# Down slabs rounded and split inside a phase's last pair, four down blocks ahead of its last product, and six old-style tiles at the head of each FFN in place of five

**Profile.** How to read it: one execution, slowest core, us unless ns; L and a number is a source line. 1 busy time by engine, 2 the same in 40 slices (tenths; PEclk the granted TensorE clock), 3 DMA queues, 4 the chain that set the end, 5 groups by cost and what they waited for, 6 DMA issues and landing times.

```text
span 3606.1 us, 49977 instructions
## 1 busy us (share of the span) xinstructions
PE 3515.3 (97%) x19400; PEld 2950.5 (82%) x19400; DVE 2311.9 (64%) x4317; ACT 1692.5 (47%) x3259; POOL 0.2 (0%) x4
## 2 busy tenths in 40 slices
PE   9998999999999999999999999999999999999999
PEld 7898878877888987898888877888977677788887
DVE  6576656556785767576665566775766786666643
ACT  5354454554353545444555543553545443444432
POOL 0000000000000000000000000000000000000000
PEclk9999999999999999999999999999999999999999
DMA  3334331112323332323320112232323222233332
GB/s 129 100 103 138 114 93 34 45 48 68 97 85 103 94 114 67 106 90 116 88 71 27 48 59 85 94 102 80 118 64 106 66 65 88 74 94 94 94 94 70
DMA packets 170628, 308.52 MB, mean 86 GB/s; under 512 B 19030, under 2 KB 23287, under 8 KB 170392
## 3 DMA queue, kind: packets, MB, share of 16 engines
q1 hardware_dynamic: 169624, 304.54, 27.5%
q10 hardware_dynamic: 768, 0.79, 0.1%
HBM read 300.27 MB, written 4.72 MB: 85 GB/s over the span
## 4 chain that ended last, share of the span: by engine, by line
PE 90%; DVE 5%; ACT 3%; issue 1%; DMA 0%; SPq 0%; DVEq 0%; ACTq 0%
PE bank L2464 20%; PE bank L2473 20%; PE bank L2465 20%; PE bank L2499 6%; PE bank L2502 6%; PE bank L2501 6%; PE bank L2452 2%; PE bank L2447 1%; PE bank L2542 1%; PE bank L2635 1%; DVE w_lo L3209 1%; PE bank L2645 1%; PE bank L2510 1%; PE bank L2562 0%; DVE page_r L3262 0%
## 5 line engine op out<-in xcount | busy, mean ns | idle before, releaser
L2464 PE MATMUL bank<-page_r,w_hi 128*128 128x512 f32 (+1 forms) x3382 | 1363.5, 403 | 38.3 <-DVE w_lo L3209 31.0
L2473 PE MATMUL bank<-page_r,w_lo 128*128 128x512 f32 (+1 forms) x3382 | 1338.6, 396 | 0.0
L2465 PE MATMUL bank<-page_r,w_hi 128*128 128x512 f32 (+1 forms) x3382 | 1328.6, 393 | 0.0
L2464 PEld LDWEIGHTS bank<-page_r,w_hi 128*128 128x128 f32 x3382 | 640.9, 189 | 196.8 <-DVE w_lo L3209 35.1
L2787 ACT ACTIVATE w_hi<-raw 128x512 fp32r<-128x512 f32 x848 | 522.0, 626 | 593.5 <-PE bank L2473 588.9
L2473 PEld LDWEIGHTS bank<-page_r,w_lo 128*128 128x128 f32 x3382 | 639.9, 189 | 143.5
L2465 PEld LDWEIGHTS bank<-page_r,w_hi 128*128 128x128 f32 x3382 | 641.0, 190 | 140.1 <-issue 3.6
L3209 DVE TENSOR_TENSOR w_lo<-raw,w_hi 128x512 fp32r<-128x512 f32 x848 | 561.2, 685 | 130.8 <-ACT w_hi L2787 130.3
L2499 PE MATMUL bank<-page_r,w_hi 128*128 128x256 f32 x1904 | 539.1, 283 | 18.4 <-DVE w_lo L3241 12.1
L2502 PE MATMUL bank<-page_r,w_lo 128*128 128x256 f32 x1904 | 537.5, 282 | 0.0
L2501 PE MATMUL bank<-page_r,w_hi 128*128 128x256 f32 x1904 | 537.4, 282 | 0.0
(11 more groups left out here) (322 smaller groups left out, 3471.0 us busy)
## 6 DMA issues: line engine op xcount, KB each, us to landing
raw<-weights SPq DMA_DIRECT2D x848, 256.0 KB, 2.6
raw<-pairs SPq DMA_DIRECT2D x272, 256.0 KB, 2.7
page_f<-x_t SPq DMA_DIRECT2D x8, 256.0 KB, 5.3
bias_rows<-page_f SPq DMA_DIRECT2D x8, 256.0 KB, 2.0
page_f<-bias_rows SPq DMA_DIRECT2D x8, 256.0 KB, 2.7
out_t<-page_f SPq DMA_DIRECT2D x12, 128.0 KB, 1.8
cst<-consts SPq DMA_DIRECT2D x4, 272.0 KB, 5.2
page_f<-mem_t SPq DMA_DIRECT2D x8, 128.0 KB, 5.1
```

The costliest lines, as they stand in the source:

```text
L2464: self.e.matmul(o, hi, X.hi[kt], start=first, stop=False)
L2465: self.e.matmul(o, hi, X.lo[kt], start=False, stop=False)
L2473: last = self.e.matmul(o, lo, X.hi[kt], start=False, stop=final)
```

**Timings so far.**

| what | value |
|---|---|
| median time | 3606.04 us |
| profiled execution, its time and span | 3607.97 us, 3606.1 us |
| PE busy | 3515.3 us (97%) |
| VectorE busy | 2311.9 us (64%) |
| ScalarE busy | 1692.5 us (47%) |
| mean granted TensorE clock | 0.991 |
| PE idle in 9 us at the eight phase ends (near 124, 300, 1122, 1298, 1489, 1667, 2425, 2600 us) | 3.09, 3.08, 3.09, 3.09, 2.31, 3.09, 3.08, 2.67 us |
| stretches of 2 us with a granted clock between 0.5 and 0.98 after phase ends | after five of the eight |
| VectorE busy in 1040 to 1060 us, before and at the first pair of an FFN | 17.80 of 20 us |

**Computes.**

```python
def swiglu(x, w_gu, w_down):
    gate, up = jnp.split(x @ w_gu, 2, axis=-1)
    return (jax.nn.silu(gate) * up) @ w_down
...
    h = layer_norm(DEEPNORM_ALPHA * x + 0.5 * swiglu(x, ffn1_w_gu, ffn1_w_down), ln_g[0], ln_b[0])
...
    return layer_norm(DEEPNORM_ALPHA * h + 0.5 * swiglu(h, ffn2_w_gu, ffn2_w_down), ln_g[2], ln_b[2])
```

**Change tried.** The last pair of a phase now calls a generator at four places between its products, which loads down slabs and rounds and splits three of them. Four blocks of the first down product are issued after the last pair's q7 and before its q4; the rest of that product follows as before. Operands for these get their number of tiles up front. ALONE goes from 5 to 6, so that each FFN has 16 pairs (64 in all, before 68) and one more old-style tile; the tables of weights follow.

```diff
--- before.py
+++ after.py
@@ -31,8 +31,8 @@
 T5_MAX_DIST = 128
 
 SLAB = 4
-NSLAB = 1120 - 4 * 68
-NPAIR = 68
+NSLAB = 1120 - 4 * 64
+NPAIR = 64
 NRAW = 14
 NHI = 9
 LOADED = 7
@@ -45,7 +45,7 @@
 CONST_PARTS = 4
 NGAIN = 48
 UNIT = SLAB * P
-ALONE = 5
+ALONE = 6
 FIRST = 11
 QUARTERS = ("a11", "a21", "a22", "a12")
 
@@ -745,11 +745,11 @@
             yield "V"
         yield from self.rms_norm(X, name, after, stats.early, k["scale"])
 
-    def update(self, mat, H, scale, stats, tiles=8, k0=0, beside=None):
+    def update(self, mat, H, scale, stats, tiles=8, k0=0, beside=None, begun=None):
         if beside:
             beside = self.bg.add(beside)
         for m in range(tiles):
-            w = Later(self.product(mat, m, H, k0=k0))
+            w = begun if begun and m == 0 else Later(self.product(mat, m, H, k0=k0))
             while not w.done:
                 self.bg.tell(w)
                 if not w.done:
@@ -960,7 +960,7 @@
         self.raws.give(lo, p.k[name])
         self.bg.now += 1.42
 
-    def paired(self, mat, js, X, H, head, ahead):
+    def paired(self, mat, js, X, H, head, ahead, follow):
 
 
         take = self.pages.take
@@ -992,6 +992,8 @@
                 self.pages.give(prev.t, prev.k["h2"])
             if cur:
                 step(cur)
+                if not nxt:
+                    next(ahead)
                 self.pair_product(cur, "q5", cur.c, True)
                 cur.b = self.banks.take_covered()
                 k.will(scalar="seed")
@@ -1000,8 +1002,13 @@
             if nxt and n == 0:
                 step(nxt)
             step(nxt)
+            if not cur:
+                for _ in range(SLAB):
+                    self.bg.tell(follow)
             if prev:
                 self.pair_product(prev, "q4", prev.b, False, prev.k["c22"])
+            if cur and not nxt:
+                next(ahead)
             if cur:
                 k.will(scalar="p5")
                 self.pair_keep(k, "p5", k["q5"], cur.c, cur.t, 0)
@@ -1039,12 +1050,12 @@
                 self.banks.give(cur.a, k["silu1"])
             step(nxt)
             step(later)
-            if not nxt:
+            if cur and not nxt:
                 next(ahead, None)
             prev, cur = cur, nxt
 
     def ffn(self, source, X, up, down, scale, early, after, scaled=None, mem=None):
-        H = Operand()
+        H = Operand(FIRST)
         pairs = [m for j in range(ALONE) for m in (j, FT + j)]
         self.until(len(pairs) * DT)
         if early:
@@ -1090,18 +1101,26 @@
         def ahead(blocks):
             self.until(blocks)
             s = self.next_block // SLAB
-            for i in range(LOADED - 1):
-                self.loaded(s + i)
+            self.loaded(s + 1)
             yield
+            self.loaded(s + 2)
+            yield
+            self.rested(s)
+            yield
+            self.loaded(s + 3)
+            self.rested(s + 1)
+            yield
+            self.loaded(s + 4)
             self.rested(s + 2)
 
         head.step(until=6)
-        self.paired(up, range(ALONE, FIRST), X, H, head, ahead(FIRST * DT))
-        part, H = H, Operand()
+        follow = Later(self.product(down, 0, H))
+        self.paired(up, range(ALONE, FIRST), X, H, head, ahead(FIRST * DT), follow)
+        part, H = H, Operand(FT - FIRST)
         head = self.pair(up, FIRST, FT + FIRST)
         left = FIRST * DT
         for m in range(DT):
-            w = Later(self.product(down, m, part))
+            w = Later(self.product(down, m, part)) if m else follow
             while not w.done:
                 self.bg.tell(w)
                 left -= 1
@@ -1112,9 +1131,10 @@
             self.Rt[m] = k["sum"]
             self.banks.give(w.value, k["sum"])
         self.drop(part, w.value.full)
-        self.paired(up, range(FIRST, FT), X, H, head, ahead(NSLAB * SLAB))
+        follow = Later(self.product(down, 0, H, k0=FIRST))
+        self.paired(up, range(FIRST, FT), X, H, head, ahead(NSLAB * SLAB), follow)
         self.drop(X, (self.lanes["pair"].tensor, self.lanes["pair"].raised[0]))
-        return self.update(down, H, scale, Spread(self, after, after.count == 2), k0=FIRST, beside=mem)
+        return self.update(down, H, scale, Spread(self, after, after.count == 2), k0=FIRST, beside=mem, begun=follow)
 
     def project(self, mat, mt, X, n=512, product=None):
         b = yield from product or self.product(mat, mt, X, n)
```

**Estimate beforehand.** TensorE was taken to bound the kernel in the FFNs, losing time only at seams. The sum 3606 - 23.5 - 8.5 - 12.1 - 6 + 5 = 3561 us, with 4 us kept back, gave 3565 us, between 3554 and 3582.

**After the run.** New time over old: 0.9876, so faster.

The changed kernel takes 3560.97 us, the median of four runs (3560.6 to 3561.3), against 3605.22 us for the kernel before in the same comparison. The ratio is 0.9876, with a 95% interval of 0.9859 to 0.9893: 44 us less.

What follows compares the result with a forecast made beforehand.

Steps and rivals of the forecast that it cites:

- The gaps at the phase ends: At eight phase ends PE waits before q4, then for the pair's tail and first split: 23.5 us, nearly all to go.
- early splits and four blocks ahead: At phase ends, four blocks (2.8 us) split during the pair fill the first wait; six more (4.2 us) cover the tail.
- The low clock: 1.2 GHz stretches after five phase ends, 1.7 us each, 8.5 us in all; about 6 us more behind the first pair's wait.
- The first pair's wait: In three FFNs, sums and pair preparation share an old-style tile; a sixth tile separates them and removes 12.1 us.
- The price: Four pairs made in the old style: 16 blocks of 0.70 us replace 28 of 0.355 us, costing 5 us in all.
- small waits: Waits expected to stay, for which 4 us were kept back from the forecast gain.

**Why the prediction was right and where a step of it failed.**

Four terms first. A pair is the gate and the up tile of one hidden tile, made by seven half-width products named q1 to q7, of which q7 is the last but one and q4 the last; an old-style tile is made by plain blocks at the head of an FFN, where VectorE also makes the operand sums and the first pair's preparation; a phase end is where the pairs stop and the down blocks start; a slab is four blocks of weights, which ScalarE rounds and VectorE splits before TensorE (PE) may use them.

The main cause of the 44 us: at the eight phase ends the first down slab's rounding and split were issued behind the last pair's own work, on ScalarE and on VectorE. Before, the starts of PE's matmuls lay 2.85 us apart ahead of the first down block and 0.79 us apart ahead of q4, where 0.12 us is usual; now no gap is left there, 8 x (2.73 + 0.67) = 27.2 us, and the low clock behind five of them is gone. With the phase ends changed alone the kernel took 3570.59 us against 3603.27: 32.7 of the 44 us. The timeline of the kernel before at the first phase end (start us, us, engine, line):

```profile
123.67 0.39 PE L2499 MATMUL bank<-page_r,w_hi 128*128 128x256 f32 x1 [0.51 <-DVE page_f L3275]
...
125.08 0.28 PE L2502 MATMUL bank<-page_r,w_lo 128*128 128x256 f32 x1
125.47 0.42 DVE L3287 TENSOR_TENSOR page_f<-page_f,bank 128x256 f32<-128x256 f32 x1 [1.32 <-PE bank L2502]
125.92 0.63 ACT L2829 ACTIVATE page_r<-page_f 128x512 fp32r<-128x512 f32 x1 [3.76 <-DVE page_f L3287]
126.46 2.82 ACT L2787 ACTIVATE w_hi<-raw 128x512 fp32r<-128x512 f32 x5
126.58 0.69 DVE L3292 SCALAR_TENSOR_TENSOR page_r<-page_f,page_r 128x512 fp32r<-128x512 f32 x1 [0.70 <-ACT page_r L2829]
127.19 3.09 DVE L3209 TENSOR_TENSOR w_lo<-raw,w_hi 128x512 fp32r<-128x512 f32 x5
...
127.94 0.59 PE L2464 MATMUL bank<-page_r,w_hi 128*128 128x512 f32 x1 [2.58 <-DVE w_lo L3209]
```

The slab had landed at 124.37 us, and ScalarE was idle until 125.92, yet it rounded the pair's result first (L2829) and the slab only from 126.46 on (L2787). At all eight phase ends 1.9 to 2.2 us passed between the landing and the rounding. The split (L3209) then follows the pair's last subtraction (L3292) at once. Rounded and split right at its landing, 0.6 and 0.7 us, the slab would have been ready near 125.7 us, an estimate from these rows: about 0.5 us of the 2.73 us was the transfer's, the rest was order.

The steps one by one.

- **The gaps at the phase ends, 23.5 us forecast.** The order that makes the gaps was named rightly for VectorE; ScalarE's part in it, the rounding behind the pair's, was not named. The size was a little low, 27.2 us by starts. The forecast took idle time from windows of busy time, and a busy matmul reaches 0.16 us into the gap behind it, since its recorded 0.28 us is longer than its pitch of 0.12 us; two of the eight windows, those with 2.31 and 2.67 us, also ended inside the gap. Of the 31.0 us that PE waited for splits of old-style slabs, the phase ends have 20.6 us (8 x 2.58); their wait for the addition ahead of q4, 4.1 us, has a row of its own, which the forecast counted under the same 31.0.
- **What closes them: early splits and four blocks ahead.** Both were needed, and the splits do more. With the splits left to where the first down block asks for them the kernel took 3573.99 us, 13 us more, with 1.65 us of wait at a phase end although the slab had landed. With the splits early but no blocks ahead of q4 it took 3567.09 us, 6 us more, eight waits of 0.6 us. In the kernel with late splits the slab was rounded early, so its gap is VectorE's order alone. The Trainium skill, "TensorE: Matmul & The Clock Gate", in the table at its head, gives VectorE's queue as a strict first-in, first-out one. The trace agrees: in that kernel VectorE was idle until 124.77 us and the slab's rounding was done near 124.3, yet the split starts at 125.64, behind the pair's two instructions at 124.77 and 125.30.
- **The low clock, 8.5 and 6 us forecast.** The stretches at 1.2 GHz fell from 64.6 to 32.2 us in the two profiled executions, at half speed about 16 us of time against 14.5 forecast. By place: the five behind phase ends (17.1 us) and the three at the heads of FFNs (13.7 us) are gone, 8.5 and 6.8 us of time; elsewhere there are 33.9 us before and 32.2 after. The stretches follow gaps: before, those of 2.85 us were followed by one in five cases of eight; a gap of 1.92 us, in the kernel with late splits, in none of eight. The Trainium skill, "TensorE: Matmul & The Clock Gate", section "Part 1: The HAM clock gate (the "warmup" mystery)", says that the throttled state is the default and activity releases it. The trace agrees in these eight places, where each low stretch stands behind an idle one and ends with PE at work.
- **The first pair's wait, 12.1 us forecast.** The wait went, but the reason given for it failed, that VectorE makes the operand sums and the first pair's preparation within the same old-style tile. With six tiles and the sums moved back into that tile the kernel took 3555.55 us, less than the changed kernel, and the first pair started on time. What counts is the amount of VectorE's work between the normalisation and the first pair against TensorE's time until it. With five tiles and two of the four sums left out, which takes 5.6 us of VectorE's work per FFN, the kernel took 3551.31 us against 3570.59 with all of them, and the gap of 4.4 us went although sums and preparation still shared a tile. That run also took roundings from ScalarE, so it shows that the work is the cause, not on which of the two engines. The sixth tile gives 11.2 us more of TensorE time and asks of VectorE four splits and a gate's two instructions, about 4 us at 0.60 us from start to start and the 0.70 us that it waits between those two. The timeline of before has VectorE back to back in the 4.4 us of the gap:

```profile
1055.64 0.40 PE L2473 MATMUL bank<-page_r,w_lo 128*128 128x512 f32 x1
1060.06 0.55 PE L2499 MATMUL bank<-page_r,w_hi 128*128 128x256 f32 x1 [4.01 <-DVE w_lo L3241]
```

```profile
1056.28 1.22 DVE L3220 TENSOR_TENSOR raw<-raw 128x1024 f32<-128x1024 f32 x1
1057.42 1.28 DVE L3262 SCALAR_TENSOR_TENSOR page_r<-page_f,page_r 128x512 fp32r<-128x512 f32 x2
1058.62 0.68 DVE L3226 TENSOR_TENSOR raw<-raw 128x512 f32<-128x512 f32 x1
1059.22 0.68 DVE L3241 TENSOR_TENSOR w_lo<-raw,w_hi 128x512 fp32r<-128x512 f32 x1
```

- **The size of that term.** Three short gaps stay at the head of each later FFN, 0.73, 0.83 and 0.90 us between starts. Before there was one of 4.4 us in each of the three and one of 1.1 us in two of them. Less the usual pitch (0.23 us, or 0.12 us between half-width matmuls) that is 14.5 us before and 5.6 us after, so 9 us given back, not 12.1.
- **The price, 5 us.** Four pairs as 16 blocks of 0.70 us in place of 28 of 0.355 us. The sixth tile alone took the kernel to 3593.53 us from 3603.27, 9.7 us less, where the forecast had 12.1 + 6 - 5 = 13 us; with the 9 us of the step above it is 10.

The terms summed to 3561 us, the forecast put 4 us on top for small waits and said 3565 us, between 3554 and 3582; the time is 3560.97. The closeness of the sum is in part luck. The traces give 27.2 + 9 + 16 - 5, about 47 us, and the spans of the two profiled executions differ by 47.3 us: the gaps at the phase ends gave some 4 us more than forecast, the heads of the FFNs 3 us less, the low clock 2 us more. The medians differ by 44.3 us only, since the profiled execution of the kernel before took 3607.97 us, 2.8 us above the median.

A new gap in the first FFN, 1.51 us between two starts near 306 us, is put down to the constants' transfer for 1.1 us. This wait is there, with 0.3 to 1.1 us, in all five traced kernels that put four down blocks ahead of q4. The kernel without these blocks, whose slabs are loaded and split as early, has none, nor has the one with only the sixth tile. So the early slab loads alone do not bring it; how the blocks ahead do stays open.

**What to carry to other kernels.**

Where one stage ends and the next begins, look at the order on each helper engine, not only at the transfers: work for the next stage that is issued behind the last stage's tail waits for all of it. Issue it one product earlier, and put independent work of the next stage ahead of the last product that waits. Where a critical engine waits for a helper's backlog at a seam, compare amounts between two fixed points first; here leaving out work gave 19 us, moving it by a tile gave 5 us, and a slightly dearer form that asks less of the helper can pay for itself.

**What the runs showed of the hardware that was not expected.**

A short gap had no price beyond itself, a longer one could have. At the phase ends gaps of 1.92 us between two starts were followed by no low clock in eight cases; gaps of 2.85 to 2.91 us were, in five cases of eight in the kernel before and in four of eight in the one with only the sixth tile. Gaps of 4.4 us at the head of an FFN were followed by one in all six cases, three in the kernel before and three in the one with the phase ends changed alone. Each low stretch behind a phase end cost 1.7 us, so that a 2.85 us gap cost up to 4.4 us, 2.73 of them by itself.

The clock's low stretches also move where nothing was changed: the kernel before has one of 3.4 us near 558 us behind a gap of 2.62 us; the changed kernel has the same gap, 2.61 us near 548 us, and no low stretch. This gap (2.6 us, in one kernel 3.0) and one of 2.5 us, near 1857 us in the kernel before, are in all eight traces, and four of the sixteen were followed by a low stretch. The same shows in the times of one kernel: ten executions of the kernel before took 3601.78 to 3609.76 us, with a mean granted clock of 0.992 or 0.993 in the three shortest and 0.990 in the longest. A difference of a few us between single executions of two kernels can therefore be the clock's.
